# A two-layer hybrid decoder trunk: output projection in three passes, second modulation as rows, first tile's router ahead

### What does this kernel compute?

```python
def reference(x, c, w_ada, b_ada, w_in, ...):
    c_act = jax.nn.silu(c)
    for l in range(DEPTH):                                   # DEPTH 2, S 256, D 1024
        mod = (c_act @ w_ada[l] + b_ada[l])[:, None, :]
        sh1, sc1, g1, sh2, sc2, g2 = jnp.split(mod, 6, axis=-1)
        u = layer_norm(x) * (1.0 + sc1) + sh1
        (a_q, a_kv, a_kr, m_q, m_k, m_v, m_i, m_f, m_o,
         c_b, c_c, c_h, d_q, d_k, d_v) = split_cols(u @ w_in[l])
        y_a = mla_mixer(a_q, a_kv, a_kr, ...)                 # 4 heads, causal softmax
        y_b = mlstm_mixer(m_q, m_k, m_v, ...)                 # 4 heads
        y_c = short_conv_mixer(c_b, c_c, c_h, sc_w[l])
        y_d = diff_attn_mixer(d_q, d_k, d_v, ...)             # 8 maps, causal softmax
        mix = jnp.concatenate([y_a, y_b, y_c, y_d], axis=-1) @ w_out[l]
        x = layer_norm(DN_ALPHA * x + g1 * mix) * ln1_g[l] + ln1_b[l]
        u2 = layer_norm(x) * (1.0 + sc2) + sh2
        ffn = grouped_moe(u2, w_router, b_router, w1[l], w3[l], w2[l])
        x = layer_norm(DN_ALPHA * x + g2 * ffn) * ln2_g[l] + ln2_b[l]
    return x

def grouped_moe(u, w_router, b_router, w1, w3, w2):           # 16 experts in 4 groups, width 256
    scores = jax.nn.sigmoid((t @ w_router).astype(jnp.float32))
    sel = scores + b_router
    grp_score = jnp.sum(lax.top_k(sel.reshape(-1, N_GROUPS, E_PER_GROUP), 2)[0], axis=-1)
    _, gidx = lax.top_k(grp_score, TOPK_GROUPS)               # best group, then its top 2 experts
    ...
    h = jax.nn.silu(jnp.einsum('td,edf->tef', t, w1)) * jnp.einsum('td,edf->tef', t, w3)
    y = jnp.einsum('tef,efd->td', h * gates.astype(h.dtype)[..., None], w2)
```

### What was edited?

- The output projection uses `w_hi` and `w_lo` (three float32r passes). ScalarE makes the high parts in 16 pieces, one behind each attention map, GpSimd the low parts of the four weight tiles; the high part of y goes to `u_hi`, its low part is computed by VectorE into `y_lo`. The high parts of the weights take slots 4 to 7, so all five first expert loads wait for the end of the projection.
- Shift and scale of the second modulation are summed over partitions as rows (four 512-wide products, three of them in front of the last values of the attention), copied by ScalarE, and laid into columns by two DMAs.
- Tile 0's router products stand ahead of tile 1's transposes. ScalarE's conversion of the first expert chunks moves behind the post-norm.
- The slot matrix is made with one VectorE instruction for each tile instead of four, and the first expert's products start on each sorted chunk's high part and take the low parts last.

```diff
@@ -69,6 +69,9 @@
...
 W_HIGH = ((7, 8, 9), (2, 0, 1))
+W_OUT_HIGH = (4, 5, 6, 7)
+W_OUT_PIECES = 4
+Y_ORDER = (4, 5, 0, 1, 6, 7, 2, 3)
 E_RAW = (4, 5, 6, 7, 3)
...
@@ -542,15 +547,14 @@
...
                 sp.wait_ge(*Y(w_free, NW_IN))
-                for c in range(len(E_RAW) - 1):
-                    load_up(l, c)
                 for e in range(2):
...
                 sp.wait_ge(*Y(mix_done, 2 * W_OUT_TILES))
-                load_up(l, len(E_RAW) - 1)
+                for c in range(len(E_RAW)):
+                    load_up(l, c)
                 for e in range(N_EXP):
@@ -594,12 +598,21 @@
...
                     nc.gpsimd.memset(mod_acc[:, 0:2 * D], 0.0).then_inc(acc_zero, 1)
+                def out_low(s):
+                    pool.wait_ge(*Y(out_hi_ready, (s + 1) * W_OUT_PIECES))
+                    nc.gpsimd.tensor_tensor(w_lo[s][:, :, 0:256], w_ring[s][:, :, 0:256],
+                                            w_hi[W_OUT_HIGH[s]][:].bitcast(F32)[:, :, 0:256], ALU.subtract).then_inc(out_lo_ready, 1)
+                for s in range(W_OUT_TILES - 1):
+                    out_low(s)
                 root(2, slice(0, 8))
+                out_low(W_OUT_TILES - 1)
                 for t in range(NT):
...
                 if l < DEPTH - 1:
-                    pool.wait_ge(*Y(cols2, 1))
+                    pool.wait_ge(*Y(row2_done, 4))
                     pool.wait_ge(*Y(rows_g, 6))
...
@@ -766,7 +778,20 @@
...
                                          ACT.Copy).then_inc(rows_g_out, 1)
+                def out_high(piece):
+                    s, part = divmod(piece, W_OUT_PIECES)
+                    if part == 0:
+                        act.wait_ge(*arrivals["w", l, NW_IN + s])
+                    ks = slice(part * KC // W_OUT_PIECES, (part + 1) * KC // W_OUT_PIECES)
+                    nc.scalar.activation(w_hi[W_OUT_HIGH[s]][:, ks, 0:256], w_ring[s][:, ks, 0:256],
+                                         ACT.Copy).then_inc(out_hi_ready, 1)
+                act.wait_ge(*Y(acc_rest, 1))
                 for at, m in enumerate(MAP_AT):
+                    if at == 12:
+                        act.wait_ge(*Y(conv_ready, 1))
+                        nc.scalar.activation(u_hi[:, 4:6, :], cbT[:], ACT.Copy).then_inc(y_out_act, 1)
                     act.wait_ge(*Y(s_done, at + 1))
@@ -787,31 +812,50 @@
...
                                              bias=nr_em[:, 0, 1, h:h + 1]).then_inc(decay_ready, 1)
+                    out_high(at)
+                def row2_evict(q):
+                    act.wait_ge(*Y(row2_done, q + 1))
+                    if q == 0:
+                        act.wait_ge(*Y(conv_ready, 1))
+                    nc.scalar.activation(row2[:, q * 512:(q + 1) * 512], bank[q][0:1, :], ACT.Identity,
+                                         bias=1.0 if q >= 2 else 0.0).then_inc(row2_out, 1)
+                    if q % 2 == 1:
+                        act.wait_ge(*Y(row2_out, q + 1))
+                        act.dma_start(mcol[:, 1, q // 2, :], row2[:, (q // 2) * D:(q // 2 + 1) * D].rearrange(
+                            "o (p k) -> o p k", k=KC)).then_inc(cols2_in, 16)
+                for q in range(3):
+                    row2_evict(q)
                 for n, (b, c0) in enumerate(((4, 0), (5, 6), (6, 2))):
+                    if n == 2:
+                        row2_evict(3)
                     act.wait_ge(*Y(y_t, n + 1))
-                    nc.scalar.activation(uT[:, c0:c0 + 2, :], bank[b][:, :].rearrange("p (c s) -> p c s", c=2),
+                    nc.scalar.activation(u_hi[:, c0:c0 + 2, :], bank[b][:, :].rearrange("p (c s) -> p c s", c=2),
                                          ACT.Copy).then_inc(y_out_act, 1)
...
                 ln_load(1, "ln1_b")
-                for c in range(len(E_HIGH)):
-                    up_high(l, c)
                 def norm_high(t):
                     act.wait_ge(*Y(xn_ready, t + 1))
+                    if t == 0:
+                        act.wait_ge(*Y(mix_done, 2 * W_OUT_TILES))
                     nc.scalar.activation(xn_hi[:, t, :], xn[:, t, :], ACT.Copy).then_inc(xn_hi_ready, 1)
                 norm_high(0)
-                evict_x(4, 1)
+                evict_x(4, 1, 0)
+                up_high(l, 0)
+                evict_x(4, 1, 1)
                 norm_high(1)
+                up_high(l, 1)
                 act.wait_ge(*Y(ln1_used, 1))
...
                                      ACT.Sigmoid).then_inc(score_ready, 1)
+                up_high(l, 2)
                 for k in range(KC):
...
@@ -1139,7 +1183,7 @@
...
                     dve.wait_ge(v, chain[0])
-                V.tensor_tensor(uT[:, 4:6, :], y, cbT[:], ALU.mult).then_inc(conv_ready, 1)
+                V.tensor_tensor(cbT[:], y, cbT[:], ALU.mult).then_inc(conv_ready, 1)
                 for t in range(NT):
@@ -1251,12 +1295,19 @@
...
                         diff_squares()
+                        dve.wait_ge(*Y(y_out_act, 1))
+                        V.tensor_tensor(y_lo[:, 0:2, :], cbT[:], u_hi[:].bitcast(F32)[:, 4:6, :],
+                                        ALU.subtract).then_inc(y_lo_ready, 1)
                     if p == 7:
...
                 mlstm_y()
+                for n, c0 in enumerate((0, 6, 2)):
+                    dve.wait_ge(*Y(y_out_act, n + 2))
+                    V.tensor_tensor(y_lo[:, 2 * n + 2:2 * n + 4, :], bank[4 + n][:, :].rearrange("p (c s) -> p c s", c=2),
+                                    u_hi[:].bitcast(F32)[:, c0:c0 + 2, :], ALU.subtract).then_inc(y_lo_ready, 1)
                 if l < DEPTH - 1:
@@ -1285,14 +1336,11 @@
...
                     variance(t)
-                    if t == NT - 1:
-                        dve.wait_ge(*Y(cols2, 1))
-                        mod_columns(1, 7)
-                        norm_low(0)
                     dve.wait_ge(*Y(rstd_ready, 4 + 2 * t))
                     normalise(t).then_inc(xn_ready, 1)
-                    if t == NT - 1:
-                        nc.vector.sem_inc(ln1_used, 1)
+                nc.vector.sem_inc(ln1_used, 1)
+                norm_low(0)
+                dve.wait_ge(*Y(cols2_in, 32))
                 evict_x(4, 1, 1)
...
@@ -1336,23 +1384,19 @@
                 dve.wait_ge(*Y(ranks, 1))
+                V.scalar_tensor_tensor(out=place, in0=bank[0][:, COUNTS:COUNTS + 8], scalar=1.0, in1=grp, op0=ALU.add,
+                                       op1=ALU.mult)
                 link(V.tensor_reduce(most, bank[0][:, COUNTS + 8:COUNTS + 12], AX.X, ALU.max))
-                link(V.tensor_tensor(earlier, bank[0][:, COUNTS:COUNTS + 8], grp, ALU.mult))
-                V.tensor_scalar(path[0:1, 0:1], most[0:1, :], float(CAP), None, ALU.is_gt).then_inc(path_ready, 1)
                 V.tensor_scalar(over, most, float(CAP), None, ALU.is_gt)
                 link(V.tensor_scalar(fits, most, float(CAP), None, ALU.is_le))
-                V.tensor_reduce(rank, earlier.rearrange("p (t g) -> p t g", t=NT), AX.X, ALU.add)
-                V.tensor_scalar(plain, const[:, K_PLAIN:K_PLAIN + NT * N_GRP], over, None, ALU.mult)
-                link(V.tensor_scalar(row, const[:, K_ROW:K_ROW + 1].to_broadcast([P, NT]), over, None, ALU.mult))
-                link(V.scalar_tensor_tensor(out=grp, in0=grp, scalar=fits, in1=plain, op0=ALU.mult, op1=ALU.add))
-                link(V.tensor_scalar(rank, rank, fits, None, ALU.mult))
-                link(V.tensor_tensor(rank, rank, row, ALU.add))
-                for t in range(NT):
-                    for g in range(N_GRP):
-                        ins = V.tensor_scalar(to_slot_r[:, t, g * CAP:(g + 1) * CAP], const[:, K_IOTA:K_IOTA + CAP],
-                                              rank[:, t:t + 1], grp[:, t * N_GRP + g:t * N_GRP + g + 1],
-                                              ALU.is_equal, ALU.mult)
-                ins.then_inc(to_slot_ready, 1)
+                link(V.tensor_scalar(plain, const[:, K_PLAIN:K_PLAIN + NT * N_GRP], over, None, ALU.mult))
+                link(V.scalar_tensor_tensor(out=place, in0=place, scalar=fits, in1=plain, op0=ALU.mult, op1=ALU.add))
+                for t in range(NT):
+                    V.tensor_tensor(to_slot_r[:, t, :].rearrange("p (g s) -> p g s", g=N_GRP),
+                                    const[:, K_IOTA:K_IOTA + CAP].unsqueeze(1).to_broadcast([P, N_GRP, CAP]),
+                                    pair_rows(place[:, t * N_GRP:(t + 1) * N_GRP], CAP),
+                                    ALU.is_equal).then_inc(to_slot_ready, 1)
+                V.tensor_scalar(path[0:1, 0:1], most[0:1, :], float(CAP), None, ALU.is_gt).then_inc(path_ready, 1)
                 def choose_experts():
@@ -1586,9 +1630,14 @@
...
                     pe.matmul(bank[5][:, 256:512], ones, mod_acc[:, c0:c0 + 256], start=True, stop=True).then_inc(rows_g, 1)
-            def columns_2():
-                mod_col(7, 3, 0)
-                mod_col(7, 4, 1).then_inc(cols2, 1)
+            def row_2(q):
```

(147 more changed lines are left out.)

2 lines of the change are left out of this document (1 added, 1 removed).

### What does the profiler show before the change?

The page is one execution under the profiler, slowest core; times in us unless marked ns, Lnnn a source line. Parts: engine busy times, 40 slices in busy tenths (PEclk is TensorE's granted clock), DMA queues, the critical chain, the costliest instruction groups (busy, mean ns, idle before and its releaser), DMA issues.

```text
span 815.2 us, 9410 instructions
## 1 busy us (share of the span) xinstructions
PE 698.0 (86%) x3550; PEld 559.9 (69%) x3550; DVE 563.6 (69%) x824; ACT 309.8 (38%) x469; POOL 35.8 (4%) x32
## 2 busy tenths in 40 slices
PE   1389898989858999999848999897985999999991
PEld 1389886778846666666447998676884766666650
DVE  6796986668876666766489996564577477665527
ACT  0154445313333444454305453431233344545510
POOL 3001000001100000000120000000110000000001
PEclk9999999999679999999966899999966899999996
DMA  9969968422307999998854990941030699998811
GB/s 350 379 226 321 322 237 307 185 103 79 104 0 256 353 400 377 389 371 303 296 189 137 330 373 6 320 196 52 1 104 0 211 329 391 370 374 307 286 52 54
DMA packets 81124, 192.36 MB, mean 236 GB/s; under 512 B 10408, under 2 KB 42408, under 8 KB 81068
## 3 DMA queue, kind: packets, MB, share of 16 engines
q1 hardware_dynamic: 75240, 184.73, 62.5%
q10 hardware_dynamic: 5832, 6.94, 2.6%
HBM read 190.60 MB, written 1.05 MB: 235 GB/s over the span
## 4 chain that ended last, share of the span: by engine, by line
PE 78%; DVE 12%; issue 4%; ACT 3%; DMA 2%; POOL 1%; POOLq 0%; SPq 0%; ACTq 0%; DVEq 0%
PE bank L1761 15%; PE bank L1787 13%; PE bank L1499 11%; PE bank L1766 7%; PE bank L1497 7%; PE bank L1702 7%; PE bank L1463 3%; PE bank L1821 2%; PE bank L1740 1%; DMA ada_open<-in_w_ada 1%; PE bank L1648 1%; DVE e_lo L1002 1%; DVE us_rest L1376 1%; PE bank L1777 1%; PE bank L1476 1%
## 5 line engine op out<-in xcount | busy, mean ns | idle before, releaser
L1002 DVE TENSOR_TENSOR e_lo<-e_ring,e_hi 128x2048 fp32r<-128x2048 f32 x64 | 146.5, 2290 | 76.4 <-ACT e_hi L644 76.4
L644 ACT ACTIVATE e_hi<-e_ring 128x2048 fp32r<-128x2048 f32 x64 | 122.1, 1908 | 42.1 <-PE bank L1702 42.1
L1787 PE MATMUL bank<-e_ring,hT 128*128 128x512 f32 x256 | 115.3, 593 | 2.3 <-ACT hT L831 2.3
L1761 PE MATMUL bank<-e_hi,us_hi 128*128 128x512 f32 x256 | 104.2, 407 | 5.6 <-DVE us_lo L1381 5.6
L1761 PE MATMUL bank<-e_hi,us_lo 128*128 128x512 f32 x256 | 101.1, 395 | 0.0
L901 DVE SCALAR_TENSOR_TENSOR mod_acc<-ada_ring,c_col,mod_acc 128x1024 f32<-128x1024 f32 x59 | 74.2, 1279 | 21.8 <-DMA ada_ring<-in_w_ada 21.8
L1787 PEld LDWEIGHTS bank<-e_ring,hT 128*128 128x128 f32 x256 | 48.1, 189 | 51.1 <-issue 49.1
L1499 PE MATMUL bank<-w_hi,u_hi 128*128 128x256 f32 (+2 forms) x224 | 68.6, 306 | 8.0 <-DVE u_lo L1021 7.2
L1766 PE MATMUL bank<-e_lo,us_hi 128*128 128x512 f32 x256 | 69.4, 393 | 0.0
L1499 PE MATMUL bank<-w_lo,u_hi 128*128 128x256 f32 (+2 forms) x224 | 67.9, 303 | 0.0
L1499 PE MATMUL bank<-w_hi,u_lo 128*128 128x256 f32 (+2 forms) x224 | 67.7, 302 | 0.0
(11 more groups left out here) (259 smaller groups left out, 1201.2 us busy)
## 6 DMA issues: line engine op xcount, KB each, us to landing
e_ring<-in_w SPq DMA_DIRECT2D x128, 512.0 KB, 6.0
e_ring<-in_w SPq DMA_DIRECT2D x32, 1024.0 KB, 8.1
ada_ring<-in_w_ada SPq DMA_DIRECT2D x59, 512.0 KB, 7.8
w_ring<-in_w_in SPq DMA_DIRECT2D x20, 1024.0 KB, 6.1
ada_open<-in_w_ada SPq DMA_DIRECT2D x37, 512.0 KB, 7.6
w_ring<-in_w_out SPq DMA_DIRECT2D x8, 1024.0 KB, 5.7
w_ring<-in_w_in SPq DMA_DIRECT2D x2, 1056.0 KB, 6.0
ln_gb<-in_ln_g ACTq DMA_DIRECT2D x4, 512.0 KB, 3.8
```

Of the source, the lines that this page charges most:

```text
L644: nc.scalar.activation(e_hi[slot][:], e_ring[E_RAW[c % len(E_RAW)]][:], ACT.Copy).then_inc(e_hi_ready, 1)
L1002: V.tensor_tensor(e_lo[slot][:], e_ring[slot][:], e_hi[E_HIGH[c % len(E_HIGH)]][:].bitcast(F32), ALU.subtract).then_inc(e_lo_ready, 1)
L1761: pe.matmul(dst, u[:, h * KC // 2 + k, cols], hi[:, :, k, :], start=(h == 0 and k == 0 and q == 0), stop=False)
L1787: mm = pe.matmul(bank[banks[half]][:, :], hT[:, c * P:(c + 1) * P], w[:, c, half * 512:(half + 1) * 512], start=(start and c == 0), stop=( ...
```

### How fast was the old version?

| what | value |
|---|---|
| time, median of 3 | 808.48 us (805.39 to 816.08) |
| profiled execution: its time, its span | 817.07 us, 815.2 us |
| TensorE busy | 698.0 us, 86% of the span |
| VectorE busy | 563.6 us, 69% |
| ScalarE busy | 309.8 us, 38% |
| GpSimd busy | 35.8 us, 4% |
| mean granted TensorE clock | 0.922 |
| chain that ended last | PE 78%, DVE 12%, issue 4%, ACT 3% |

### What did the forecast say?

It took TensorE to bound attention and output projection, then a relay of post-norm, transposes, router, routing and sorting. Gains of 7 + 2 x 3.6, about 14 us, minus 7 us of preparation gave 801 us, 8 chances in 10 between 791 and 811.

### What happened to the run time?

The kernel now needs 1.0% less time.

The changed kernel takes 804.23 us (median of 20 runs, 796.37 to 814.66), the kernel before in the same comparison 810.68 us. The ratio is 0.9895 with a 95% interval of 0.987 to 0.992, so about 8.5 us less. The ratio compares fast executions only: five of the changed kernel's 20, each over 1.5% above its fastest, count as slow and are left out of it, while the medians of all 20 differ by 6.5 us. The executions of one kernel lie up to 18 us apart, and the profiled one of the changed kernel took 810.88 us, 6.7 us above its median. So single profiles are used here for where the time lies, and the ratios for how much it is.

The account below looks back on a forecast made before the run.

Parts of the forecast that it names:

- The time, 801 us and 7 us less: Whole kernel: net 7 us less, 801 us, with 8 chances in 10 between 791 and 811.
- all but the projection: Behind the projection: about 1.6 us from the modulation's columns in layer 1, 3.6 us per layer from first expert and slot matrix.
- 5 us won and 7 us paid: Output projection: 5 us less counted in layer 1 only, against 7 us in all for its preparation in both attentions.
- The projection in three passes takes 23 us: Output projection: 64 triples of passes at 0.36 us take about 23 us instead of 27.87, 5 us less per layer.
- Nothing in layer 0: Layer 0's post-norm: VectorE reaches it only after eight modulation steps waiting for DMA, so no gain is counted.
- some 2 us: Layer 0, VectorE: three new subtractions for y push the eight modulation steps back by some 2 us.
- All of it comes through in layer 1, and 1.6 us from the columns: Layer 1's second post-norm waits for the projection: the 5 us come through whole, the modulation's columns add about 1.6 us.
- First expert and slot matrix, 3.6 us in each layer: Both layers: first expert's 2.8 us wait for the last low part shrinks by 2.3 us, shorter slot matrix gives 1.3 us.
- The preparation in the attention, 3 to 4 us in each layer: Attention: ScalarE's 16 copies, a y subtraction and three row sums in TensorE's queue cost 3 to 4 us per layer.
- three row sums: Attention, TensorE's queue: counted with the copies and a y subtraction in the cost of 3 to 4 us per layer.
- named only as a danger: Attention: copies delay exponentials in full, GpSimd's subtractions finish late or slow VectorE; 9 us more per layer, 812 us; no own chance.
- 0.55 forecast: Attention, ScalarE: each of the 16 copies between its exponentials takes about 0.55 us.

### Why was the prediction right, and which of its terms were off?

The main cause of the measured outcome is the work behind the projection, not the new projection itself. The change takes 8.5 us off (ratio 0.9895); with the projection put back to plain float32 it takes 11.8 us off (ratio 0.9854). So the rest of the change gives the gain, and the three passes with their preparation cost 3.3 us net. The new slot matrix and the new order of the first expert's products alone gave 7.0 us (ratio 0.9913), which makes them the largest single part. Each of these gains is known to some 2 us on either side.

- **The time, 801 us and 7 us less.** 804.23 us and 8.5 us less were measured (6.5 us by the medians of all runs); the forecast started from 808.48 us for the kernel before, which measured 810.68 us in this comparison. Direction and size were right, in part by two errors that cancel: all but the projection was put at 8.8 us (1.6 + 7.2) and gave 11.8, the projection at 5 us won and 7 us paid, 2 us net, and it cost 3.3.
- **The projection in three passes takes 23 us.** Right: 27.87 us became 23.1 us in both layers, at a granted clock of 1.00 in both kernels. The Trainium skill, "FP8 and Floating Point Precision", section "TensorE Precision Notes", counts four passes for true float32; three passes of four would be 0.75 of the time, an estimate from that page. The trace agrees that three passes are cheaper, and shows 23.1 / 27.87 = 0.83 of the plain product.
- **Nothing in layer 0.** The forecast counted neither a gain nor a loss there. That the shorter projection gives nothing was right: eight modulation steps that wait for DMA stand between the attention and the post-norm on VectorE. With these steps cut to 16 columns the normalised tile followed the projection's start after 31.1 us instead of 39.6 us, and the kernel was 5.3 us faster. But two terms were missed. The columns gave 1.9 us in layer 0 too: with the plain projection and the rest of the change, the normalised tile followed after 35.9 us instead of 37.75, for VectorE had waited 1.11 us for TensorE's columns in layer 0 before. And the three passes cost 3.7 us there (39.6 against 35.9 us). The forecast said that the three subtractions for y push the steps back by "some 2 us" and counted nothing for it; the last step ended 18.9 us behind the projection's start instead of 15.0, so 3.9 us. The subtractions of 0.69 us each have a wait of 1.25 us for ScalarE's last high part among them, and the next loads of the ring start only when the first step frees a buffer, 3.3 us behind the projection's start instead of 0.3 us in front of it.
- **All of it comes through in layer 1, and 1.6 us from the columns.** Right within the trace: from the projection's start to the normalised tile 1 it was 31.1 us (602.01 - 570.89) instead of 37.75 (602.00 - 564.25), 6.6 us less as forecast. With the plain projection it was 36.3 us, so 1.5 us are the columns' and 5.1 us the three passes'.
- **First expert and slot matrix, 3.6 us in each layer.** Right: alone they gave 7.0 us, 3.5 us a layer. From the normalised tile 1 to the first product of the sort, layer 0 needed 14.7 us (238.60 - 223.87) instead of 16.4 us (230.63 - 214.25), and from there to the first expert 9.5 us (248.07 - 238.60) instead of 12.7 us (243.32 - 230.63). Together that is more than 3.6 us, since the first expert now starts before its last low parts are there.
- **The preparation in the attention, 3 to 4 us in each layer.** Its size came near, partly for the wrong reasons. The changed kernel's profile shows 7.1 and 3.4 us, another execution with the same instructions there 3.4 and 0.3 us. An estimate from the runs: behind the projection's start the three passes won 5.1 us in layer 1 and lost 3.7 in layer 0, and since they cost 3.3 us net, the attentions took some 4.7 us for both layers together, where 7 were forecast. The prediction counted three row sums among the costs; without the new projection they showed none (attention 45.53 us with them, 45.58 us before), as they fell into a pause in which TensorE had waited 2.19 us for VectorE before. It left out of the sum, and named only as a danger, what was the surest part: GpSimd's fourth low part stopped a VectorE product on the path for 2.5 us in each layer. Holding that low part back by one wait gave 4.8 us (ratio 0.9836 against 0.9895).
- **What stays open.** The price of ScalarE's 16 copies by themselves (0.63 us each, 0.55 forecast). In all six attentions profiled with the copies TensorE's granted clock fell to its lower level between about 8 and 16 us behind the attention's start; in none of the ten profiled without them did it fall there, so the fall goes with the copies. With one copy in place of 16 the attention was 3.3 us shorter in each layer at a clock of 0.96 and 0.93, but the ratio moved only from 0.9836 to 0.9823, less than its interval. How far the clock falls differs between executions: the same instructions in layer 0 took 52.68 us at 0.84 and 48.97 us at 0.93.

### What carries over to other kernels?

When a faster matrix product needs operands made beside a tight relay of engines, price the relay first: here the product became 5 us shorter in each layer, and the whole of it, with its preparation, still made the kernel 3.3 us slower. Put GpSimd's long elementwise instructions where VectorE reads from PSUM or waits, not beside VectorE instructions with two SBUF inputs on the path; one wait in the right place was worth 4.8 us. A gain ahead of a chain on another engine is only worth what that engine's own work leaves of it, and small work put in front of that chain can cost more than its own time where loads hang on its first step. The cheapest gains were at the hand-over behind it, where the first product was made to start before its last operand.

### What did the runs show of the hardware?

A VectorE instruction with two tensor inputs in SBUF made no visible progress while a GpSimd subtraction of 4.5 us ran: a 128x512 product took 3.20 us instead of 0.68, a modulation step 3.80 instead of 1.28, two 128x256 products 4.03 instead of 0.75. In each case it ended within a normal duration behind GpSimd's end. A VectorE instruction with one operand in PSUM kept its time (0.69 us for a 128x512 subtraction beside GpSimd). The Trainium skill, "Advanced Engine Details and Errata", section "Mode Summary", says that VectorE's second SBUF port is shared with GpSimd, so that GpSimd's instructions and VectorE's two-port instructions block each other; the traces show such a block for VectorE instructions with two SBUF inputs. The Trainium skill, "VectorE: DVE Perf Modes", section "Two Vector instructions with no wait between them", names the second of two SBUF inputs as what goes through the shared interface, which fits the PSUM case.

The granted clock of the same instructions was not the same in two executions, 0.84 and 0.93 in layer 0's attention, and the stretch was 3.7 us longer at the lower one. In the changed kernel's profiled execution TensorE had the lower of its two levels (1.2 GHz) from 141 to 146 us and again from 161 to 166 us, and the full one (2.4 GHz) from 147 us on between them; a pair of the products with v took 0.63 us in the first stretch and 0.39 us in the second window. These are the windows:

```profile
141.00:146.00 5.00, 5.00 (x25) 4.35 (x26) 1.71 (x5) 3.28 (x12) 3.29 (x1) 0.50 0.10 38
147.00:149.50 2.50, 2.50 (x24) 2.17 (x25) 1.18 (x4) 1.20 (x6) 0.23 (x1) 1.00 0.00 0
161.00:166.00 5.00, 5.00 (x25) 4.35 (x26) 1.75 (x9) 2.39 (x6) 2.73 (x1) 0.50 0.02 5
```

Just before it first fell, TensorE had waited 0.52 us and 0.78 us for ScalarE's exponentials with the copies between them; in the kernel before these two waits were 0.50 and 0.26 us, and the clock stayed at 1.00. The 8 us that begin 8 us behind the attention's start show the fall, for layers 0 and 1, in the changed kernel:

```profile
139.56:147.56 8.00, 8.00 (x41) 5.92 (x41) 3.13 (x8) 5.93 (x21) 4.52 (x1) 0.57 0.25 97
528.47:536.47 8.00, 8.00 (x41) 5.88 (x41) 3.12 (x8) 5.92 (x21) 4.52 (x1) 0.57 0.50 200
```

and in the kernel with one copy and GpSimd's low parts clear of VectorE:

```profile
139.09:147.09 8.00, 8.00 (x68) 6.55 (x67) 5.76 (x18) 4.94 (x23) 4.53 (x1) 1.00 0.26 99
522.34:530.34 8.00, 7.14 (x59) 5.58 (x59) 5.07 (x15) 5.71 (x28) 3.21 (x1) 1.00 0.50 201
```

With the fourth low part held back and the 16 copies kept it is 0.57 in both layers, with the eight modulation steps cut and the copies kept 0.79 in both. In the kernel before, and in every other one without the 16 copies, it is 1.00 in both layers. These kernels have lower stretches elsewhere in the attention, so the copies are not the only thing that goes with a fall.
